# One fp32 decoder trunk on one core: RMSNorm's 1/rms applied at the exit from PSUM, transposes taken from the residual and placed between projection pieces, expert outputs scattered with an exact one-hot

**Profiler page.** How to read it: one execution, slowest core, us unless ns; L and a number is a source line. 1 busy time by engine, 2 the same in 40 slices (tenths; PEclk the granted TensorE clock), 3 DMA queues, 4 the chain that set the end, 5 groups by cost and what they waited for, 6 DMA issues and landing times.

```text
span 2151.3 us, 25503 instructions
## 1 busy us (share of the span) xinstructions
PE 2029.1 (94%) x9902; PEld 1678.0 (78%) x9902; DVE 1483.2 (69%) x1399; ACT 1306.4 (61%) x1275; POOL 22.3 (1%) x53
## 2 busy tenths in 40 slices
PE   5999999979998999989969999999999999999997
PEld 5877778868887877778858878888787888878886
DVE  3675565545444665664458888888888888888886
ACT  4656645544444657645547767677776767777675
POOL 2100000000000000000000000000000000000000
PEclk9999999989998999999979999999999999999999
DMA  4553455335543453455419989999998999999895
GB/s 149 161 177 112 156 173 178 123 110 181 191 142 118 157 176 118 157 173 180 176 70 371 368 329 366 338 353 339 347 373 322 363 341 350 344 346 370 322 364 227
DMA packets 195399, 522.37 MB, mean 243 GB/s; under 512 B 5913, under 2 KB 40865, under 8 KB 195281
## 3 DMA queue, kind: packets, MB, share of 16 engines
q1 hardware_dynamic: 193856, 518.28, 67.6%
q0 software_dynamic: 1136, 1.43, 0.3%
q10 hardware_dynamic: 288, 1.05, 0.1%
HBM read 519.69 MB, written 1.05 MB: 242 GB/s over the span
## 4 chain that ended last, share of the span: by engine, by line
PE 81%; DVE 9%; ACT 7%; issue 3%; DMA 0%; ACTq 0%; DVEq 0%; POOLq 0%
PE psum L713 25%; PE psum L715 25%; PE psum L714 25%; DVE sb_wlo L1675 3%; ACT sb_whi L1242 2%; PE psum L1083 1%; PE psum L1068 1%; PE psum L1100 1%; DVE sb_qk L1768 1%; DVE sb_Blo L1665 1%; PE psum L920 1%; DMA sb_xn<-in_mem_dram 0%; ACT sb_gqk L1359 0%; ACT L1269 0%; PE psum L940 0%
## 5 line engine op out<-in xcount | busy, mean ns | idle before, releaser
L2087 DVE TENSOR_TENSOR sb_mlo<-sb_mraw,sb_mhi 128x2048 fp32r<-128x2048 f32 x336 | 767.9, 2292 | 143.1 <-ACT sb_mhi L1545 140.1
L1545 ACT ACTIVATE sb_mhi<-sb_mraw 128x2048 fp32r<-128x2048 f32 x336 | 643.7, 1919 | 291.5 <-PE psum L715 291.5
L1675 DVE TENSOR_TENSOR sb_wlo<-sb_raw,sb_whi 128x1024 fp32r<-128x1024 f32 (+1 forms) x310 | 373.5, 1208 | 393.9 <-ACT sb_whi L1242 391.7
L1242 ACT ACTIVATE sb_whi<-sb_raw 128x1024 fp32r<-128x1024 f32 (+1 forms) x310 | 322.8, 1046 | 351.2 <-PE psum L715 332.5
L713 PE MATMUL psum<-sb_mhi,sb_Bhi 128*128 128x512 f32 x896 | 367.7, 410 | 2.1 <-DVE sb_Blo L2092 2.0
L715 PE MATMUL psum<-sb_mhi,sb_Blo 128*128 128x512 f32 x896 | 353.4, 394 | 0.0
L714 PE MATMUL psum<-sb_mlo,sb_Bhi 128*128 128x512 f32 x896 | 353.4, 394 | 0.0
L713 PE MATMUL psum<-sb_whi,sb_Hhi 128*128 128x512 f32 (+1 forms) x664 | 265.1, 399 | 22.1 <-DVE sb_wlo L1675 5.9
L714 PE MATMUL psum<-sb_wlo,sb_Hhi 128*128 128x512 f32 (+1 forms) x664 | 259.7, 391 | 0.0
L715 PE MATMUL psum<-sb_whi,sb_Hlo 128*128 128x512 f32 (+1 forms) x664 | 259.6, 391 | 0.0
L713 PEld LDWEIGHTS psum<-sb_mhi,sb_Bhi 128*128 128x128 f32 x896 | 168.7, 188 | 46.1 <-issue 8.9
(11 more groups left out here) (308 smaller groups left out, 2412.9 us busy)
## 6 DMA issues: line engine op xcount, KB each, us to landing
sb_mraw<-in_moe_w_dram SPq DMA_DIRECT2D x170, 2048.0 KB, 8.3
sb_raw<-in_w_in_dram SPq DMA_DIRECT2D x64, 1024.0 KB, 5.0
sb_raw<-in_ffn_w_dram SPq DMA_DIRECT2D x30, 1024.0 KB, 5.0
sb_raw<-in_x_wkv_dram SPq DMA_DIRECT2D x16, 1024.0 KB, 5.2
sb_raw<-in_gla_proj_dram SPq DMA_DIRECT2D x8, 1024.0 KB, 5.0
sb_raw<-in_m_proj_dram SPq DMA_DIRECT2D x8, 1024.0 KB, 5.0
sb_raw<-in_w_out_dram SPq DMA_DIRECT2D x8, 1024.0 KB, 5.0
sb_raw<-in_x_wq_dram SPq DMA_DIRECT2D x8, 1024.0 KB, 5.1
```

The source lines that it names most:

```text
L1242: act.activation(split_piece(whi, k, p, kind, w)[0:rows], raw_piece(k, p, kind, w)[0:rows], ACT.Copy)\
L1545: act.activation(ring(n)[0], raw_part(n), ACT.Copy).then_inc(L["m_hi"], 1)
L1675: dve.tensor_tensor(split_piece(wlo, k, p, kind, w)[0:rows], raw_piece(k, p, kind, w)[0:rows], split_piece(whi, k, p, kind, w)[0:rows].bit ...
L2087: dve.tensor_tensor(lo, raw_part(n), hi.bitcast(F32), ALU.subtract).then_inc(L["m_lo"], 1)
```

**Old kernel.**

- median of 3 runs: 2154.14 us (2152.63 to 2154.8)
- the profiled execution's own time: 2154.3 us
- its span: 2151.3 us
- TensorE busy: 2029.1 us (94%), 9902 matmuls
- VectorE busy: 1483.2 us (69%)
- ScalarE busy: 1306.4 us (61%)
- mean granted TensorE clock: 0.984 of full

**Computes.**

```python
D_MODEL, SEQ, DEPTH, N_EXPERTS, TOP_K = 1024, 256, 2, 8, 2      # float32 throughout

def rms_norm(x, g):
    return x * lax.rsqrt(jnp.mean(x * x, axis=-1, keepdims=True) + EPS) * g

def swiglu(h, w13, w2):
    gate, up = jnp.split(h @ w13, 2, axis=-1)
    return (jax.nn.silu(gate) * up) @ w2

def moe_swiglu(h, router, w13, w2):
    logits = h @ router
    top_val, top_idx = lax.top_k(logits, TOP_K)
    top_w = jax.nn.softmax(top_val, axis=-1)
    gate = jnp.sum(jax.nn.one_hot(top_idx, N_EXPERTS) * top_w[..., None], axis=-2)
    for e in range(N_EXPERTS):
        out = out + gate[..., e:e + 1] * swiglu(h, w13[e], w2[e])

for l in range(DEPTH):
    h = rms_norm(x, norm_mix[l])       # z = h @ w_in -> q, k, v, gates of two head groups (4 + 4 heads)
    x = x + hybrid_mixer(h, ...)       # gated linear attention, mLSTM, two projections, w_out
    h = rms_norm(x, norm_xattn[l])
    x = x + cross_attention(h, rms_norm(mem, norm_mem[l]), x_wq[l], x_wkv[l], x_wo[l])
    h = rms_norm(x, norm_ffn[l])
    x = x + (swiglu(h, ...) if l == 0 else moe_swiglu(h, ...))
return rms_norm(x, norm_final)
```

**Change tried.**

- The activations are turned from `x` itself, with the gain applied at the read-out as before; `1/rms` is applied to the products: as a per-partition scale where tokens are the partitions, and by a multiplication with a row `inverse_row` (made by TensorE from a diagonal) where tokens are the free axis. `x / rms` is no longer written to `xn` ahead of the turns.
- Turns are issued between pieces of the neighbouring projections; four PSUM banks now rotate for groups and four for turns, and heads use one bank each for scores and rows where they used two.
- The three narrow products of the mixer (16, 4 and 4 columns of weights) become one 68 wide, after the first large block.
- The memory's norm and turns move from the start into the front blocks of layer 0.
- An expert's output is scaled by the slot's gate as it is split into an fp32r pair, and scattered by two fp32r matmuls with a 0/1 matrix in place of one fp32 matmul.

```diff
-BLOCKS = [(name, j) for name, n in (("g_q", 1), ("g_k", 1), ("m_q", 1), ("m_k", 1), ("g_v", 2), ("m_v", 2), ("g_g", 2),
-                                    ("m_o", 2), ("a_gla", 2), ("a_m", 2), ("gla_proj", 2), ("m_proj", 2), ("w_out", 2),
-                                    ("x_wk", 2), ("x_wv", 2), ("x_wq", 2), ("x_wo", 2)) for j in range(n)]
+BLOCKS = [("g_v", 0), ("g_q", 0), ("g_k", 0), ("m_q", 0), ("m_k", 0), ("g_v", 1)] + [
+    (name, j) for name in ("m_v", "g_g", "m_o", "a_gla", "a_m", "gla_proj", "m_proj", "w_out", "x_wk", "x_wv", "x_wq", "x_wo")
+    for j in range(2)]
...
-GROUP_BANKS = 2
+GROUP_IN = (0, 1, 4, 5)
+GROUP_BANKS = len(GROUP_IN)
+TURN_IN = (2, 3, 6, 7)
+VEC_BANK = 4
...
-                pe.wait_ge(L["xn_ready"], past("xn_ready") + 1)
-                pe.wait_ge(L["xn_second"], past("xn_second") + 1)
-                if l == 1:
-                    pe.wait_ge(L["y_done"], 2 * TT)
                 for j in range(4):
-                    turn("mix_t", xn, j)
+                    if l == 1 and j % 2 == 0:
+                        pe.wait_ge(L["y_done"], TT * (j // 2 + 1))
+                    turn("mix_t", x, j)
+                if l == 0:
+                    turn_vectors(0)
+                rows_out(0, H, turn_name="mix_t")
+                pe.wait_ge(L["diagonal"], past("diagonal") + TT)
+                ps = begin("inverse", 0)
+                for a in range(TT):
+                    ins = pe.matmul(ps[:, a * P:(a + 1) * P], ones[:, :], cols[:, a, :], start=True, stop=True)
+                end(ins)
 
                 pe.wait_ge(L["small_lo"], past("small_lo") + 1)
                 small = (wsmall_hi, wsmall_lo)
                 ps = begin("small", 0)
                 for k in range(KC):
-                    if k % 2 == 0:
-                        wait_turned(pe, "mix_t", k // 2)
-                    product(ps[0:RANK, 0:S], both(H, ALL, k, ALL), both(small, ALL, k, slice(0, RANK)),
-                            start=(k == 0), stop=(k == KC - 1))
-                for k in range(KC):
-                    ins = product(ps[0:HEADS, S:2 * S], both(H, ALL, k, ALL), both(small, ALL, k, slice(RANK, RANK + HEADS)),
+                    ins = product(ps[0:SMALL, 0:S], both(H, ALL, k, ALL), both(small, ALL, k, ALL),
                                   start=(k == 0), stop=(k == KC - 1))
                 end(ins)
-                ps = begin("small", 1)
-                for k in range(KC):
-                    ins = product(ps[0:HEADS, 0:S], both(H, ALL, k, ALL),
-                                  both(small, ALL, k, slice(RANK + HEADS, RANK + 2 * HEADS)),
-                                  start=(k == 0), stop=(k == KC - 1))
-                end(ins)
-                channels_out(0, H)
                 channels_out(1, H)
+                channels_out(2, H)
...
-                    ps = bank[2 + n % 2]
+                    ps = bank[2]
...
-                pe.wait_ge(L["xn_ready"], past("xn_ready") + 2)
-                pe.wait_ge(L["xn_second"], past("xn_second") + 2)
-                for j in range(4):
-                    turn("x_t", xn, j)
+                rows_out(24, H, after=lambda p: after_memory(24, p))
+                rows_out(25, H, after=lambda p: after_memory(25, p))
...
-                pe.wait_ge(L["xn_ready"], past("xn_ready") + 3)
-                pe.wait_ge(L["xn_second"], past("xn_second") + 3)
-                pe.wait_ge(L["x_exp"], past("x_exp") + TT * HEADS)
-                pe.wait_ge(L["x_pt_sb"], past("x_pt_sb") + HEADS)
-                pe.wait_ge(L["x_o_sb"], past("x_o_sb") + HEADS)
-                for j in range(4):
-                    turn("ffn_t", xn, j)
-                for j in range(4):
-                    wait_turned(pe, "ffn_t", j)
-                for a in range(TT):
-                    wait_moved(pe, "x_wo", 1, a)
-
-                GATE, UP, Y = (0, 5), (1, 6), ((3, 4), (2, 7))
+
+                def turn_added(j):
+                    for a in range(TT):
+                        wait_moved(pe, "x_wo", j, a)
+                    turn("ffn_t", x, 2 * j)
+                    turn("ffn_t", x, 2 * j + 1)
+
+                def after_output(p):
+                    if p == 1:
+                        pe.wait_ge(L["x_exp"], past("x_exp") + TT * HEADS)
+                        pe.wait_ge(L["x_pt_sb"], past("x_pt_sb") + HEADS)
+                        pe.wait_ge(L["x_o_sb"], past("x_o_sb") + HEADS)
+                        turn_added(0)
+
+                rows_out(29, H, after=after_output)
+
 
...
-                            pe.matmul(bank[b][:, :], gatedT[:, a * P:(a + 1) * P], yacc[:, c * 512:(c + 1) * 512],
-                                      start=True, stop=True).then_inc(L["m_scatter_ps"], 1)
+                            pe.matmul(bank[b][:, :], placedT[:, a * P:(a + 1) * P], yhl[:, 0, c * 512:(c + 1) * 512],
+                                      start=True, stop=False)
+                            pe.matmul(bank[b][:, :], placedT[:, a * P:(a + 1) * P], yhl[:, 1, c * 512:(c + 1) * 512],
+                                      start=False, stop=True).then_inc(L["m_scatter_ps"], 1)
...
-                            act.activation(yacc[:, 0:512], bank[4][:, :], ACT.Copy).then_inc(L["m_y_left"], 1)
-                            act.activation(yacc[:, 512:1024], bank[5][:, :], ACT.Copy).then_inc(L["m_y_right"], 1)
-
-                        def gates_turned(e):
-                            act.wait_ge(L["m_gates_ps"], ps * NE + (e + 1))
-                            if e > 0:
-                                act.wait_ge(L["m_scatter_ps"], (ps * NE + e) * 4)
-                            act.activation(gatedT, bank[6][:, 0:S], ACT.Copy).then_inc(L["m_gates_sb"], 1)
+                            act.wait_ge(L["m_gates_sb"], ps * NE + (e + 1))
+                            for c in range(2):
+                                act.activation(yhl[:, 0, c * 512:(c + 1) * 512], bank[4 + c][:, :], ACT.Copy,
+                                               scale=slot_gate[:, 0:1]).then_inc(L["m_y_hi"], 1)
...
-                def first_tile(n):
+                def invert(n):
                     dve.wait_ge(L["root_done"], past("root_done") + n + 1)
-                    op(dve.reciprocal(rstd2[:, :], rstd2[:, :]), L["inverse_done"], n + 1)
-                    op(dve.tensor_scalar(xn[:, 0, :], x[:, 0, :], rstd2[:, 0:1], None, ALU.mult), L["xn_ready"], n + 1)
...
+                def read_inverse():
+                    ps, mv_, v = group("inverse", 0)
+                    wait_group(dve, "inverse", 0)
+                    op(dve.tensor_copy(inverse_row[:, :], ps[:, 0:S]), mv_, v)
+
+                def read_small():
+                    ps, mv_, v = group("small", 0)
+                    wait_group(dve, "small", 0)
+                    op(dve.tensor_tensor(grow[:, 1, :], ps[64:64 + HEADS, 0:S], inverse_row[64:64 + HEADS, :], ALU.mult))
+                    op(dve.tensor_tensor(grow[:, 0, :], ps[32:32 + HEADS, 0:S], inverse_row[32:32 + HEADS, :], ALU.mult))
+                    op(dve.tensor_tensor(lrT[:, :], ps[0:RANK, 0:S], inverse_row[0:RANK, :], ALU.mult), mv_, v)
+                    dve.wait_ge(vec_in, VEC_DMAS * 16 * (l + 1))
+                    op(dve.tensor_scalar(grow[:, 1, :], grow[:, 1, :], gbias[:, 1:2], None, ALU.add))
+                    op(dve.scalar_tensor_tensor(grow[:, 2, :], grow[:, 1, :], -1.0, grow[:, 1, :], ALU.mult, ALU.max),
+                       L["gate_z"], 1)
+
+                def read_front(name, j, a):
+                    if name not in COLUMN_BLOCKS:
+                        return
+                    ps, mv_, v = group(name, j, a)
+                    wait_group(dve, name, j, a)
+                    if name in ("g_q", "g_k"):
+                        dst = (gqT if name == "g_q" else gkT)[:, 2 * a:2 * a + 2, :]
+                    else:
+                        c = (0 if name == "m_q" else 4) + 2 * a
+                        dst = cin[:, c:c + 2, CONV_W - 1:]
+                    op(dve.tensor_tensor(dst, ps[:, :].rearrange("p (c s) -> p c s", c=2),
+                                         inverse_row[:, :].unsqueeze(1).broadcast_to([P, 2, S]), ALU.mult), mv_, v)
...
+                        def gates_turned(e):
+                            dve.wait_ge(L["m_gates_ps"], ps * NE + (e + 1))
+                            if e > 0:
+                                dve.wait_ge(L["m_scatter_ps"], (ps * NE + e) * 4)
+                            dve.tensor_scalar(placedT[:, :], bank[6][:, 0:S], 0.0, None, ALU.is_gt)
+                            dve.tensor_reduce(slot_gate[:, 0:1], bank[6][:, 0:S], axis=AX.X, op=ALU.add)\
+                                .then_inc(L["m_gates_sb"], 1)
+
+                        def outputs(e, c):
+                            dve.wait_ge(L["m_y_hi"], (ps * NE + e) * 2 + (c + 1))
+                            dve.scalar_tensor_tensor(yhl[:, 1, c * 512:(c + 1) * 512], bank[4 + c][:, :], slot_gate[:, 0:1],
```

(172 more changed lines are left out.)

416 lines of the change are left out of this document (216 added, 200 removed).

**Effect.** Change in run time: -3.9%.

| | before | after |
|---|---|---|
| median | 2154.47 us | 2071.48 us (2069.13 to 2072.05) |
| ratio | | 0.9613, 95% interval 0.9597 to 0.963 |
| span of the profiled execution | 2151.3 us | 2069.5 us |
| TensorE busy, matmuls | 2029.1 us, 9902 | 1994.1 us, 9814 |
| TensorE not busy (span less busy) | 122.2 us | 75.4 us |

What follows compares the result with a forecast made beforehand. TensorE, busy 94% of the span, was taken to bound the kernel; savings of 11.5 + 17 + 9 + 28 + 9 + 12 less 6 us lost, about 80, gave 2074 us, range 2045 to 2105.

Steps and rivals of the forecast that it cites:

- Narrow products: Mixer's narrow products: 144 matmuls of 256 columns become 48, 96 fewer at 0.12 us each, saving 11.5 us.
- Scatter: Experts' scatter: fp32 records of 32.4 us become 64 fp32r matmuls at 0.24 us, 15.4 us, saving 17 us.
- strongest rival: Experts: VectorE falls behind the weights' split, some 12 us lost per expert, 2170 us; slower by over 0.2% given 0.03.
- The start: First 17.4 us, ending with the memory's norm, shrink to what x, gains and first weights need: about 9 us gained.
- Norms: Three norm gaps give 9 to 10 us each, 28 in all; half-clock matmuls after each some 3, 9 in all.
- Threaded turns of branches, merge and queries: Threading the turns of the two branches, the merge and the queries gives perhaps 12 us.
- Losses: Making the inverse row, single banks for the heads' scores and later read-outs: 6 us lost.

Runs made afterwards that it cites:

- three kernels with the same work there: The changed kernel with turns in blocks (2095.68 us), the same with statistics first (2108.1 us), and with all four parts put back (2140.56 us).

**Why the prediction was right, and which terms were mis-sized.**

The time (2071.48 us against 2074 forecast) and the direction were right, and so was the reason given: TensorE bounds the kernel, and the change pays by what it takes from TensorE's work and pauses. **The main cause is pauses of TensorE that the change removed, with the slow matmuls around them: 26.1 us by placing the turns between pieces of projections, 12.4 us by taking the norms' squares, root and reciprocal off the path, 12.2 us by moving the memory's norm away from the start, together 50.7 of the 83.0 us.** Each number is what came back when that part alone was put back (the statistics: on top of the turns), by runs beside the kernel before on the same chip. Of the rest, 12.2 us are the three narrow products made one, 8.9 us the scatter, and 13.5 us stayed when all of these were put back at once; that remainder holds the dropped `x / rms` pass, products that wait only for their own quarter of the turns, the banks and the order of the first blocks, which no run separates. The sum, 85.3 us, is 2.3 above the whole, within the intervals, each about 3.5 us either way and so about 5 us for the worth of one part.

- **Narrow products, 11.5 us forecast.** Three products as before gave 2081.7 us, a worth of 12.2 us. Right within the noise: 96 matmuls fewer, at the 0.12 us by which one of 256 columns moves the chain. In the traces the two stretches that hold them differ by 9.9 us.
- **Scatter, 17 us forecast.** With the fp32 scatter back the kernel took 2078.41 us: 8.9 us, and in the traces the stretch of the experts differs by 8.7. This term was mis-sized by a factor of two. It set the union of the fp32 records, 32.4 us or 1.01 each, against the chain's 0.24 us for an fp32r matmul. A union of records includes the pipeline's tail, which the next matmul covers: the chain has 0.86 us for an fp32 scatter. Like against like, the step is 0.86 - 0.46 = 0.40 us, 32 times 12.8 us. About 4 us of that were lost again: nearly 2 where weight loads wait for VectorE's split of the experts' weights (4.5 us of waits against 0.5 with the old scatter, of which less than half reaches the products: a load 0.33 us late makes them 0.16 us late), and 2 at the very end, where the last scatters wait 1.64 us for the output's split against 0.69. The forecast held VectorE's new work to be mostly hidden, and so it was. The forecast's strongest rival, that VectorE falls behind and the kernel takes 2170 us, did not come: in the stretch of the experts VectorE is busy for 885 of 1021 us and TensorE's waits there come to 7.2 us. The Trainium skill, FP8 and Floating Point Precision, TensorE Precision Notes, says that true FP32 takes four passes through the array; the trace agrees, with 0.86 us against 0.23 us for a single fp32r matmul of the same size, 3.7 times as long.
- **The start, 9 us forecast.** With the memory's norm first the kernel took 2083.24 us: 12.2 us. Without the memory's norm ahead of it the first large product starts at 16.22 us and not at 29.97.
- **Norms, 28 us for the gaps and 9 for the slow clock after them.** The statistics gave 12.4 us and threading 4.2 us at the two feed-forward norms (3.2 + 1.0); and with all parts put back the stretches of these three norms were still 14.7 us shorter than before (6.2 + 5.2 + 3.3). That is about 31 us in all where 37 was forecast; the same stretches of the changed kernel, less 4.0 us for the narrow products, give 29.5. Layer 1's routing was over-counted: that stretch gained 5.5 us, since TensorE, no longer waiting for the norm, waits 7.1 us for the logits, which wait behind VectorE's gain row. That row arrives only at 1036.57 us, a DMA wait of 3.70 us. In the kernel before, the multiplication by that row was done before the logits were ready, and TensorE waited 0.6 us for them. Nothing was run to separate this last point; it is read from the chain.
- **Threaded turns of branches, merge and queries, 12 us forecast.** With the turns in blocks the two stretches from the heads to the attention lengthened by 11.1 and 13.2 us, 24 us: twice the forecast, which gave no working for this term. Each block costs its turns' read-outs before the first product, and slower matmuls around the gaps (in layer 0, 8.7 us idle against 0.8, and 3.2 us of slower matmuls).
- **Losses, 6 us forecast, for the inverse row, single score banks and later read-outs.** With all parts put back, the stretches from the heads to the attention were 2.3 and 4.3 us longer than in the kernel before, 6.6 us. That looks like the forecast and is not firm: in three kernels with the same work there the six stretches were 0 to 4.3 us longer than before, and the two of them at a granted clock of 0.99 of full by 0.1 us at most. Whether the new order brings the lower clock or chance does is open. TensorE's waits there did grow, for the low weights (4.6 against 2.8 us) and for ScalarE's read-out of the heads (1.7 against 0.7); no run separates the single banks.

So the close total owes something to luck, as errors cancel: scatter and norms some 8 and 6 us too high, threading 12 and the start 3 too low.

The clock took part, but not through its mean, 0.984 before and 0.985 after. Around layer 0's feed-forward norm the granted clock was 0.76 of full over 28 us, with the matmul at 0.43 us, the lower level of 1.2 GHz, after 13 us without a product (6.16 us idle, 16 turns in 3.65 us, 3.06 us idle); in the changed kernel it was 1.00, and 0.23 us throughout. The Trainium skill, TensorE: Matmul & The Clock Gate, What's actually happening, gives an idle array the lower of the two speeds; this trace agrees, with those two numbers.

**What to carry to other kernels.**

Where one engine bounds a kernel, list its pauses at the stage boundaries and ask of each operation there whether it must precede the next product: a scale per row can wait for the exit from PSUM, and a transpose can stand between pieces of the projection before. Size what is removed by the step in the chain on both sides, never by the busy time of a group on one side: records overlap, and a group's sum overstated the narrow products more than twofold. Put parts back one at a time, and once together, to see that they add.

**What was not expected of the hardware.**

- A turn cost twice as much after a long pause: 16 fp32 turns took 3.65 us after a pause of 5.07 us, and 8 took 0.87 us between products. Moving these turns therefore saves more than their wait.
- 68 columns of weights cost no more per matmul than 4 did: 279 to 290 ns against 276 ns for 256 moving columns, so three narrow products became one with a third of the matmuls.
